# Products on different rows or columns of TensorE alternated, and products grouped by kind, in a two-branch decoder layer

### Which function is being tuned?

```python
ps = p_shift + mu_shift * (prev - p_shift)
r, k, v, wl, al = split_cols(ps, SHIFT_SIZES)           # wl, al: 64 columns each
w = w0 + tanh(wl) @ w_decay2                            # "sg" in the kernel
a = sigmoid(a0 + al @ w_iclr2)                          # "aa"
...
logf, i_pre = log_sigmoid(f_b + b_f), i_b + b_i         # 8 + 8 gate columns of h @ w_in
...
s = einsum('bhtd,bhsd->bhts', qc, kc) * w_ts            # scores, "mS"
num = einsum('bhts,bhsd->bhtd', s, vc) + w_in[..., None] * einsum('bhij,bhtj->bhti', C, qc)   # "mn"
den = sum(s, axis=-1) + w_in * einsum('bhj,bhtj->bht', n, qc)                                 # "md"
h = num / maximum(abs(den), exp(-m_t))[..., None]
```

### What does the change do?

Five pairs of steps or parts of steps are rewritten. (1) `sg` and `aa` become one step: the products of weight rows 0 to 63 and of rows 64 to 127 alternate. (2) `if` and `ii` become one step: the eight products of the forget gate, written to PSUM partitions 0 to 7, alternate with those of the input gate, now written to partitions 32 to 39. VectorE copies the latter to a new tile `iraw`, which the later gate step reads. (3) `mS` takes both heads of each pair (`e` = 0, 1), alternating. (4) In `mn` and `md` all eight quadrant products (64 rows by 64 columns of TensorE) come first, then all eight of full height; only the first pair carries the start flag. (5) Four small products with an identity in `if2` become transposes. Slots of a merged step are taken together ahead of its first product. The step list loses `aa`, and one of two `mS`.

```diff
--- before.py
+++ after.py
@@ -337,6 +337,7 @@
     k.nums, k.den2, k.Cm, k.Ct = sb("nums", (128, 4, 128)), sb("den2", (128, 4, 128)), sb("Cm", (128, 4, 65)), sb("Ct", (128, 4, 65))
     k.Cb = sb("Cb", (128, 4, 65), BF16)
     k.ga8, k.negMp, k.zero8, k.mhalf = sb("ga8", (8, 256)), sb("negMp", (8, 256)), sb("zero8", (8, 1)), sb("mhalf", (128, 1))
+    k.iraw = sb("iraw", (8, 256))
     k.gx8, k.Mx, k.Bnp, k.dd8 = sb("gx8", (8, 770)), two("Mx", (8, 257)), two("Bnp", (8, 256)), sb("dd8", (8, 2, 8))
     k.gtokp, k.decp = sb("gtokp", (128, 2, 2, 8)), sb("decp", (128, 2, 4))
     k.g3, k.gmid = sb("g3", (72, 768), BF16), sb("gmid", (8, 512), BF16)
@@ -1709,11 +1710,11 @@
 ix:0 v:0 L:0:3 ct:0:2 ig:0 cm:0:2 U:-1 rkv:1:0:0 A:0:1 L:1:2 qk:0:3 T:0:3 T:1:2 bon:0:1 Y:-2 L:0:4 sg:1:0 L:1:3 A:0:4 ct:0:3 id:0
 A:0:2 T:1:3 T:0:4 H:-1 L:0:5 zb:0:1 L:1:4 Y:-1 A:1:4 T:1:4 W:0 ip:0 T:0:5 sqy:-1:0 A:0:3 cm:0:3 m5:-1:1 rkv:1:0:1 A:1:3 T:1:5
 sqy:-1:1 var:-1:0 rkv:1:0:2 pre1:1:0 if2:0 T:0:6 L:1:5 var:-1:1 post2:-1:0 A:2:0 sq:1:0 gl:-1:0:0 mE:0:0:0 T:1:6 za:0:0 post2:-1:1
-mw:0:0 gl:-1:0:1 mS:0:0:0 mE:0:0:1 qk:1:0 mS:0:0:1 mk:0:0 aa:1:0 kk:1:0 tk:1:0 ep:1:0 ct:1:0 gl:-1:1:0 U:0 gl:-1:1:1 up:-1:0
-mn:0:0 A:1:2 pre2:1:0 mu:0:0 up:-1:1 A:2:2 gl:-1:2:1 mc:0:0 pre3:1:0 md:0:0 L:2:1 mf:0:0 H:0 rkv:1:1:1 rkv:1:1:2 sg:1:1 gl:-1:2:0
-pre1:1:1 sq:1:1 T:2:2 m4:0:0 rkv:1:1:0 L:2:2 bon:1:0 mE:0:1:0 aa:1:1 A:3:0 W:1 kk:1:1 mb:0:0 L:2:3 tk:1:1 mS:0:1:0 mk:0:1 up:-1:2
-L:3:1 U:1 T:2:3 pre2:1:1 Y:0 gl:-1:3:0 ep:1:1 gl:-1:3:1 T:2:4 mw:0:1 up:-1:3 A:1:1 L:3:2 L:2:4 T:3:2 A:2:3 A:2:4 mE:0:1:1 H:1
-L:3:3 L:2:5 T:2:5 T:3:3 mS:0:1:1 cm:1:0 out:-1:0 m5:0:0 A:2:1 out:-1:1 Y:1 A:3:2 W:2 T:2:6 T:3:4 pre3:1:1 fin:-1 mc:0:1 if:1 L:3:4
+mw:0:0 gl:-1:0:1 mE:0:0:1 qk:1:0 mS:0:0 mk:0:0 kk:1:0 tk:1:0 ep:1:0 ct:1:0 gl:-1:1:0 U:0 gl:-1:1:1 up:-1:0 mn:0:0 A:1:2 pre2:1:0
+mu:0:0 up:-1:1 A:2:2 gl:-1:2:1 mc:0:0 pre3:1:0 md:0:0 L:2:1 mf:0:0 H:0 rkv:1:1:1 rkv:1:1:2 sg:1:1 gl:-1:2:0 pre1:1:1 sq:1:1 T:2:2
+m4:0:0 rkv:1:1:0 L:2:2 bon:1:0 mE:0:1:0 A:3:0 W:1 kk:1:1 mb:0:0 L:2:3 tk:1:1 mk:0:1 up:-1:2 L:3:1 U:1 T:2:3 pre2:1:1 Y:0 gl:-1:3:0
+ep:1:1 gl:-1:3:1 T:2:4 mw:0:1 up:-1:3 A:1:1 L:3:2 L:2:4 T:3:2 A:2:3 A:2:4 mE:0:1:1 H:1 L:3:3 L:2:5 T:2:5 T:3:3 mS:0:1 cm:1:0
+out:-1:0 m5:0:0 A:2:1 out:-1:1 Y:1 A:3:2 W:2 T:2:6 T:3:4 pre3:1:1 fin:-1 mc:0:1 if:1 L:3:4
 """.split()
 
 
@@ -1802,21 +1803,14 @@
 def pe_P_sg(k, s, pr):
     pe, m, QA = k.nc.tensor, k.m, k.QA
     pe.wait_ge(*m.at("tw", "p", s))
-    pb = QA.fill(pe, "sg", s, pr)
+    sg = QA.fill(pe, "sg", s, pr)
+    aa = QA.fill(pe, "aa", s, pr)
     for b in range(2):
-        hp = 2 * pr + b
-        i = mm(pe, pb[:, b * 256:(b + 1) * 256], k.wlora[0:64, hp * 128:(hp + 1) * 128], k.ps12[0:64, :])
+        w = slice((2 * pr + b) * 128, (2 * pr + b + 1) * 128)
+        i = mm(pe, sg[:, b * 256:(b + 1) * 256], k.wlora[0:64, w], k.ps12[0:64, :])
+        j = mm(pe, aa[:, b * 256:(b + 1) * 256], k.wlora[64:128, w], k.ps12[64:128, :])
     i.then_inc(QA.full, 1)
-
-
-def pe_P_aa(k, s, pr):
-    pe, m, QA = k.nc.tensor, k.m, k.QA
-    pe.wait_ge(*m.at("tw", "p", s))
-    pb = QA.fill(pe, "aa", s, pr)
-    for b in range(2):
-        hp = 2 * pr + b
-        i = mm(pe, pb[:, b * 256:(b + 1) * 256], k.wlora[64:128, hp * 128:(hp + 1) * 128], k.ps12[64:128, :])
-    i.then_inc(QA.full, 1)
+    j.then_inc(QA.full, 1)
 
 
 def pe_P_kk(k, s, pr):
@@ -1969,25 +1963,17 @@
 
 
 def pe_P_if(k, s):
-    pe, m, QA, hT = k.nc.tensor, k.m, k.QA, k.hTp[s % 3]
+    pe, m, QA, QV, hT = k.nc.tensor, k.m, k.QA, k.QV, k.hTp[s % 3]
     if s == 0:
         pe.wait_ge(*m.at("wgl"))
     pe.wait_ge(*QA.emptied("hT", s, 3))
-    pb = QA.fill(pe, "f", s)
+    pf = QA.fill(pe, "f", s)
+    pi = QV.fill(pe, "i", s)
     for kk in range(8):
-        i = mm(pe, pb[0:8, 0:256], k.wg[:, kk, 8:16], hT[:, kk, :], start=kk == 0, stop=kk == 7)
+        i = mm(pe, pf[0:8, 0:256], k.wg[:, kk, 8:16], hT[:, kk, :], start=kk == 0, stop=kk == 7)
+        j = mm(pe, pi[32:40, 0:256], k.wg[:, kk, 0:8], hT[:, kk, :], start=kk == 0, stop=kk == 7)
     i.then_inc(QA.full, 1)
-
-
-def pe_P_ii(k, s):
-    pe, m, QV, hT = k.nc.tensor, k.m, k.QV, k.hTp[s % 3]
-    if s == 0:
-        pe.wait_ge(*m.at("wgl"))
-    pe.wait_ge(*k.QA.emptied("hT", s, 3))
-    pb = QV.fill(pe, "i", s)
-    for kk in range(8):
-        i = mm(pe, pb[0:8, 0:256], k.wg[:, kk, 0:8], hT[:, kk, :], start=kk == 0, stop=kk == 7)
-    i.then_inc(QV.full, 1)
+    j.then_inc(QV.full, 1)
 
 
 def pe_P_if2(k, s):
@@ -1995,8 +1981,8 @@
     pe.wait_ge(*m.at("ddec", "p", s))
     pb = QV.fill(pe, "gt", s)
     for m_ in range(2):
-        mm(pe, pb[:, m_ * 16:m_ * 16 + 8], k.ga8[:, m_ * 128:(m_ + 1) * 128], i8[:])
-        mm(pe, pb[:, m_ * 16 + 8:m_ * 16 + 16], k.gx8[:, 512 + m_ * 128:640 + m_ * 128], i8[:])
+        pe.transpose(pb[:, m_ * 16:m_ * 16 + 8], k.ga8[:, m_ * 128:(m_ + 1) * 128], i8[:])
+        pe.transpose(pb[:, m_ * 16 + 8:m_ * 16 + 16], k.gx8[:, 512 + m_ * 128:640 + m_ * 128], i8[:])
     mm(pe, pb[:, 32:48], k.cs["ones8"][:], k.dd8[:].rearrange("h c k -> h (c k)")).then_inc(QV.full, 1)
 
 
@@ -2066,14 +2052,15 @@
     i.then_inc(QA.full, 1)
 
 
-def pe_P_mS(k, s, m_, e):
+def pe_P_mS(k, s, m_):
     pe, m, QV = k.nc.tensor, k.m, k.QV
     t = slice(m_ * 128, (m_ + 1) * 128)
     pe.wait_ge(*m.at("PQK", s, 3))
-    pb = v4(QV.fill(pe, "S", s, m_, e))
+    pb = [v4(QV.fill(pe, "S", s, m_, e)) for e in range(2)]
     for hp in range(4):
-        i = mm(pe, pb[:, hp, :], k.QKp[sl_(e), 4 + hp, t], k.QKp[sl_(e), hp, t])
+        i, j = (mm(pe, pb[e][:, hp, :], k.QKp[sl_(e), 4 + hp, t], k.QKp[sl_(e), hp, t]) for e in range(2))
     i.then_inc(QV.full, 1)
+    j.then_inc(QV.full, 1)
 
 
 def pe_P_mw(k, s, m_):
@@ -2104,7 +2091,8 @@
         pe.wait_ge(*m.at("Cb", 2 * s + m_ - 1))
     pb = v4(QA.fill(pe, "num", s, m_))
     for hp in range(4):
-        by_head(pe, lambda r: pb[r, hp, :], lambda r: k.Cb[r, hp, 0:64], lambda r: k.qs[r, hp, :], start=True, stop=False)
+        by_head(pe, lambda r: pb[r, hp, :], lambda r: k.Cb[r, hp, 0:64], lambda r: k.qs[r, hp, :], start=hp == 0, stop=False)
+    for hp in range(4):
         for e in range(2):
             i = mm(pe, pb[sl_(e), hp, :], vx[:, m_, 2 * hp + e, 0:64], k.PTp[e][:, hp, :], start=False, stop=True)
     i.then_inc(QA.full, 1)
@@ -2118,7 +2106,8 @@
         pe.wait_ge(*m.at("Cb", 2 * s + m_ - 1))
     pb = v4(QA.fill(pe, "den", s, m_))
     for hp in range(4):
-        by_head(pe, lambda r: pb[r, hp, :], lambda r: k.Cb[r, hp, 64:65].to_broadcast([64, 64]), lambda r: k.qs[r, hp, :], start=True, stop=False)
+        by_head(pe, lambda r: pb[r, hp, :], lambda r: k.Cb[r, hp, 64:65].to_broadcast([64, 64]), lambda r: k.qs[r, hp, :], start=hp == 0, stop=False)
+    for hp in range(4):
         for e in range(2):
             i = mm(pe, pb[sl_(e), hp, :], k.ones64[:], k.PTp[e][:, hp, :], start=False, stop=True)
     i.then_inc(QA.full, 1)
@@ -2259,12 +2248,6 @@
         hp = 2 * pr + b
         i = act_f(act, k.sg_[:, b, :], pb[:, b, :], AF.Tanh, bias=k.w0h[:, hp:hp + 1], scale=0.5)
     i.then_inc(*A.frees(QA))
-
-
-def act_P_aa(k, s, pr):
-    act, m, A, QA = k.nc.scalar, k.m, k.A, k.QA
-    if s or pr:
-        act.wait_ge(*m.at("PKHb", *((s, 0) if pr else (s - 1, 1))))
     pb = v2(QA.take(act))
     for b in range(2):
         hp = 2 * pr + b
@@ -2670,10 +2653,15 @@
     tt(v, k.oA[:, h2, :], k.y[:, h2, :], k.zs[:, h2, :], ALU.mult).then_inc(*V.put("OA", "p", s, pr))
 
 
+def dve_P_if(k, s):
+    v, V, QV = k.nc.vector, k.V, k.QV
+    pb = QV.take(v)
+    cp(v, k.iraw[:], pb[32:40, 0:256]).then_inc(*V.frees(QV))
+
+
 def dve_P_ii(k, s):
     v, m, V, QV = k.nc.vector, k.m, k.V, k.QV
     Bn, M, pB, pM, gx = k.Bnp[s % 2], k.Mx[s % 2], k.Bnp[1 - s % 2], k.Mx[1 - s % 2], k.gx8
-    pb = QV.take(v)
     v.wait_ge(*V.last)
     v.wait_ge(*m.at("sp", "p", s))
     v.tensor_tensor_scan(out=Bn[:], data0=k.epsb[0:8, 2:3].to_broadcast([8, 256]), data1=k.gx8[:, 512:768], initial=pB[:, 255:256], op0=ALU.mult,
@@ -2684,7 +2672,7 @@
         v.wait_ge(*QV.filled("gt", s - 1))
         v.wait_ge(*QV.filled("fl", s - 1, 1))
         v.wait_ge(*m.at("Pg3", s - 1))
-    stt(v, k.ga8[:], pb[0:8, 0:256], k.pgate[:, 0:1], Bn[:], ALU.add, ALU.add).then_inc(*V.frees(QV))
+    stt(v, k.ga8[:], k.iraw[:], k.pgate[:, 0:1], Bn[:], ALU.add, ALU.add).then_inc(*V.put())
     v.wait_ge(*V.last)
     v.tensor_tensor_scan(out=M[:, 1:257], data0=k.zero8[:].to_broadcast([8, 256]), data1=k.ga8[:], initial=pM[:, 256:257], op0=ALU.add,
                          op1=ALU.max).then_inc(*V.put())
@@ -2766,11 +2754,12 @@
     stt(v, k.zs[:, 2 * pr:2 * pr + 2, :], k.thz[:], 1.0, pb, ALU.add, ALU.mult).then_inc(*V.frees(QV))
 
 
-def dve_P_mS(k, s, m_, e):
+def dve_P_mS(k, s, m_):
     v, m, V, QA, QV = k.nc.vector, k.m, k.V, k.QA, k.QV
-    pb = v4(QV.take(v))
-    v.wait_ge(*QA.emptied("E", s, m_, e))
-    stt(v, k.PTp[e][:], pb, 0.03125, k.Wp[e][:], ALU.mult, ALU.mult).then_inc(*V.frees(QV))
+    for e in range(2):
```

(12 more changed lines are left out.)

### What does the profiler show before the change?

The page is one execution under the profiler, slowest core; times in us unless marked ns, Lnnn a source line. Parts: engine busy times, 40 slices in busy tenths (PEclk is TensorE's granted clock), DMA queues, the critical chain, the costliest instruction groups (busy, mean ns, idle before and its releaser), DMA issues.

```text
span 1453.1 us, 45136 instructions; the slowest of 8 cores (1437.0 to 1453.1 us)
## 1 busy us (share of the span) xinstructions
PE 1179.6 (81%) x16264; PEld 946.2 (65%) x16264; DVE 945.8 (65%) x1896; ACT 778.6 (54%) x1583; POOL 196.3 (14%) x323
## 2 busy tenths in 40 slices
PE   7892466556543689999999989999999999999986
PEld 7892345435431467777777777777777777777765
DVE  0011146355543478888878888888888888888664
ACT  1000021321231687877777678678678777767452
POOL 0010014224400002020020001002002002002000
PEclk9965675656568889999999999999999999998988
DMA  8999626544314744255656475475566554654555
GB/s 214 216 211 154 151 73 87 109 103 88 117 39 153 252 133 138 70 184 181 199 188 186 140 238 175 152 248 160 152 208 194 175 188 157 184 193 138 174 155 189
DMA packets 134833, 234.90 MB, mean 162 GB/s; under 512 B 43002, under 2 KB 44347, under 8 KB 134060
## 3 DMA queue, kind: packets, MB, share of 16 engines
q1 hardware_dynamic: 130720, 210.68, 47.2%
q0 software_dynamic: 1152, 18.12, 8.7%
q10 hardware_dynamic: 2748, 3.21, 0.9%
HBM read 236.37 MB, written 31.85 MB: 185 GB/s over the span
## 4 chain that ended last, share of the span: by engine, by line
PE 61%; DVE 12%; DMA 10%; issue 7%; ACT 6%; SPq 2%; POOL 1%; DVEq 0%; ACTq 0%; POOLq 0%
PE pv L184 39%; PE pa L184 21%; DMA sb_stg<-wblk 3%; DMA sb_wr<-wblk 3%; DMA sb_wf<-w_ada 2%; DVE sb_nd L166 2%; SPq L1597 1%; ACT L193 1%; DMA y<-sb_xp 1%; DVE sb_xp L176 1%; DMA sb_XY<-n 1%; ACT sb_junk L193 1%; DVE pv L166 0%; POOL sb_Hn L166 0%; PE pa L1777 0%
## 5 line engine op out<-in xcount | busy, mean ns | idle before, releaser
L184 PE MATMUL pv<-sb_hTp,sb_wr 128*128 128x256 bf16 x1680 | 205.2, 277 | 6.2 <-ACT sb_hTp L193 1.9
L184 PEld LDWEIGHTS pv<-sb_hTp,sb_wr 128*128 128x128 bf16 x1680 | 160.9, 99 | 33.0 <-issue 9.7
L184 PE MATMUL pa<-sb_hTp,sb_wr 128*128 128x256 bf16 x1456 | 178.7, 278 | 3.3 <-DMA sb_wr<-wblk 3.2
L184 PEld LDWEIGHTS pa<-sb_hTp,sb_wr 128*128 128x128 bf16 x1456 | 140.4, 100 | 26.4 <-issue 6.0
L193 ACT ACT_TABLE_LOAD x78 | 100.1, 1283 | 38.8 <-PE pa L184 21.1
L176 DVE SCALAR_TENSOR_TENSOR sb_acc<-sb_QKr,sb_pconv,sb_acc 128x256 f32<-128x256 f32 x192 | 84.5, 481 | 12.5 <-ACT sb_acc L193 1.8
L184 PE MATMUL pv<-sb_sT,sb_wf 128*128 128x17 f32 x384 | 79.5, 366 | 6.8 <-DMA sb_wf<-w_ada 6.1
L184 PEld LDWEIGHTS pv<-sb_sT,sb_wf 128*128 128x128 f32 x384 | 79.2, 321 | 7.1 <-issue 7.1
L166 DVE TENSOR_TENSOR sb_TT<-sb_TT,pv 128x256 bf16<-128x256 bf16 x128 | 53.9, 421 | 31.7 <-PE pv L184 11.5
L193 ACT ACTIVATE sb_NN<-pa 128x512 bf16<-128x512 f32 (+1 forms) x110 | 59.4, 547 | 9.9 <-PE pa L184 9.9
L184 PE MATMUL pv<-sb_wr,sb_mg 128*128 128x256 bf16 x512 | 59.7, 276 | 3.5 <-DVE sb_mg L166 2.0
(11 more groups left out here) (565 smaller groups left out, 2921.3 us busy)
## 6 DMA issues: line engine op xcount, KB each, us to landing
sb_wr<-wblk SPq DMA_DIRECT2D x272, 512.0 KB, 4.6
wblk<-wblk_in POOLq DMA_DIRECT2D x34, 512.0 KB, 11.6
sb_stg<-wblk SPq DMA_DIRECT2D x34, 512.0 KB, 6.8
sb_wf<-w_ada SPq DMA_DIRECT2D x24, 512.0 KB, 9.8
sb_xh<-xall SPq DMA_DIRECT2D x16, 512.0 KB, 6.0
sb_xp<-xall SPq DMA_DIRECT2D x16, 512.0 KB, 5.1
y<-sb_xp SPq DMA_DIRECT2D x16, 512.0 KB, 2.8
sb_HsR<-S SPq DMA_DIRECT2D x8, 256.0 KB, 14.0
```

Source lines behind the costliest of these rows:

```text
L184: return pe.matmul(out, lhsT=lhsT, rhs=rhs, start=start, stop=stop, skip_group_check=True)
```

### How long did it take before?

| | before |
|---|---|
| median of 3 runs | 1461.27 us (1460.99 to 1465.43) |
| profiled execution | 1454.11 us |
| its span, slowest core | 1453.1 us (cores 1437.0 to 1453.1) |
| PE busy | 1179.6 us, 81% of the span |
| PE weight loads (PEld) | 946.2 us, 65% |
| DVE (VectorE) busy | 945.8 us, 65% |
| ACT (ScalarE) busy | 778.6 us, 54% |
| POOL (GpSimd) busy | 196.3 us, 14% |
| granted TensorE clock, mean of the core | 0.879 |
| chain of work that ended last, by engine | PE 61%, DVE 12%, DMA 10%, issue 7%, ACT 6% |

### Did it help?

Faster: a run takes 1.2% less time than it did.

| | before | changed |
|---|---|---|
| median | 1461.13 us (1457.57 to 1465.43) | 1442.53 us (1440.74 to 1447.95) |
| ratio, with its 95% interval | | 0.9878 (0.9840 to 0.9916) |
| span of the profiled execution, slowest core | 1453.1 us | 1440.5 us |
| PE busy | 1179.6 us | 1138.3 us |
| DVE / ACT busy | 945.8 / 778.6 us | 940.1 / 774.2 us |

The account below looks back on a forecast made before the run. The prediction took PE to bound the prompt from about 560 us on: 16, 11, 3 and 6 us, together 36 us off PE, less 10 us back, gave 26 us net and 1435 us, range 1410 to 1455 us.

Parts of the forecast that it names:

- both terms of the sum: In the whole kernel: 36 us of work off PE, less 10 us taken back, hence 26 us net.
- That PE bounds the prompt: Prompt from about 560 us on: PE sets the time, busy for 836.4 of the last 893 us.
- The work taken off PE: Over the prompt: cheaper product groups together take 36 us off PE; the small transposes give nothing visible.
- Grouping: Numerator and denominator: 16 products fall from 1.40 us to 0.9 us, 0.5 us saved 32 times, 16 us.
- The low-rank pair: Low-rank products: alternating two groups on different rows may hide half to a whole group, 0.7 us, 16 times, 11 us.
- The gate pair: Gate products, 1.04 us for each kind: 0.7 us off each of 8 pairs, 6 us.
- the score pair: Scores, 0.39 us for each half: 0.2 us off each of 16 pairs, 3 us.
- What comes back: Over the prompt: an added VectorE copy, PSUM slot waits and VectorE following less promptly take 10 us back.
- one more VectorE copy a section: In each of 8 sections: an added VectorE copy, estimated below 0.5 us each.
- the slots of the merged steps: Merged pairs need two free PSUM slots at once and hand on the first half late; part of 10 us back.
- a VectorE that is 83% busy: Prompt: VectorE, 83 percent busy, follows PE less promptly; part of the 10 us taken back.
- The rival, about 1475 us,: Alternate products don't overlap, each of 40 merged pairs waits 1 us or more for its second slot; chance 0.07 slower.

### Why the prediction held in its outcome, and where its sum was off

The forecast was 1435 us (1410 to 1455), faster with 0.86. The time is 1442.5 us against 1461.1 us before, 18.6 us off where 26 us were forecast. The main cause of the gain is that about 53 us of products went off PE; only about a third of it reached the time, because PE then idled for 25.9 us more and its clock was low for 39 us more, which costs up to 16.2 us (both from one profiled execution of each kernel). The direction and the range held, but both terms of the sum were too small. One erred by 17 us and the other by 24 us, in opposite directions, so it is partly luck that the time lies only 7.5 us from the forecast.

**That PE bounds the prompt: right at the start, and less so once it is relieved.** Before, PE was idle for 61.9 us of a prompt of 962.1 us. With numerator and denominator grouped alone, 22.7 us of PE, the time fell by only 9.1 us (ratio 0.9936, 0.9912 to 0.9961): even the first part paid 40%. PE's waits for ScalarE rose there from 14.4 to 23.1 us, with no merged step in the kernel.

**The work taken off PE: forecast 36 us, measured about 53 us.** Grouping took 0.71 us off each of 32 groups of 16 products, not 0.5 us. I had taken a floor from narrower products, 0.44 us for 16 of 64 columns, and doubled it to 0.88 us; the 16 of 128 columns took 0.69 us. The low-rank pair cost 1.06 us for both kinds, as one kind alone did, so all of the second was hidden and not two thirds. The gate pair hid 0.96 us, not 0.7; the score pair 0.33 us, not 0.2. Before, groups of two quadrant products and of two full-height products followed each other at 0.17 us; grouped, eight of a kind take 0.34 us. The Trainium skill, "TensorEngine Tiling (Array Packing)", section "Key Properties", says that a change of tiling mode drains TensorE while tiles of one mode work independently; the trace agrees, with 1.40 us for eight short groups in turn and 0.69 us for two long ones.

**What comes back: forecast 10 us, measured about 34 us (53 less 18.6).** I had put it to one more VectorE copy a section, to the slots of the merged steps and to a VectorE that is 83% busy. The copy took 0.42 us, as estimated below 0.5 us. The load of VectorE is not it: with two of its three convolution taps left out before and after, 56 us of it, the change was worth 17.8 us, no more. The slots are a real part: the waits ahead of and behind the low-rank pair and ahead of the gate pair are 4.1, 4.5 and 3.6 us, averaged over the cores, 12.2 of the 25.9 us by which PE's idle time rose. The rest is spread over many waits of up to 1.2 us for ScalarE and VectorE.

**The cause that the sum left out: the clock.** In this kernel waits that came close together went with a fall to the halved clock. In the changed kernel the low clock held for 100.8 us of the prompt instead of 61.8 us, and at one spot of the section it began 44 times in 48 against 2 before; where I looked closer, three waits of 1.60 us together came in the 3.1 us ahead of it, and a group of 16 projection products behind it took 3.46 us instead of 1.92 us. That costs up to 16.2 us, worked out as half of the added busy time at the low clock. That the waits cause it is shown by putting work into them: with 17 useless products a section, 15 us of PE work, low time fell to 67.6 us, the low stretches at the spot to 5 of 48, and the kernel took 1436.1 us (ratio 0.9814, 0.9790 to 0.9838, against 0.9878, 0.9840 to 0.9916, of the change alone). The Trainium skill, "TensorE: Matmul & The Clock Gate", section "What's actually happening", says that the clock is set by how busy PE has been recently; these rows agree. My sum priced a wait at its own length and had no term for the clock.

**What ScalarE adds.** Its norm stage, in which four sums of squares and the table loads follow each other, makes PE wait there. With these sums taken over a quarter of the row, 20 us less ScalarE work, the kernel before gained nothing (0.9992, 0.9967 to 1.0018) and the changed one took 1435.2 us (0.9806, 0.9769 to 0.9843). PE's idle time did not fall (90.9 us), time at the low clock did (69.6 us). This agrees with ScalarE's backlog as a part of the cause, working through the clock, but the interval touches that of the change alone, and it is not settled.

**The rival, about 1475 us,** needed products that don't overlap and a wait of 1 us or more in each of 40 merged pairs. Both conditions failed: the pairs overlap nearly wholly, and the three slot waits together are 12.2 us. Its price was also not worked out: 40 us more, less the 16 us that grouping was forecast to save, would be about 1485 us.

**Alternation itself gives nothing here.** With the pairs kept together but written one kind after the other the kernel took 1443.8 us (0.9879, 0.9843 to 0.9915), the same as alternated. What the merging gives is that the two kinds stand next to each other; what the alternation gives is 3.5 us of PE in the gate pair, which the time does not show.

What stays open: whether the idle time would be gone without the slots of the merged steps, since no run took the slots apart from their neighbourhood, and why grouping alone, which has no such slots and only 6 low stretches at that spot, paid no more than 40%. The four small transposes were not run by themselves.

### What carries over to other kernels?

Put TensorE products of one tile shape together, and pair work on different halves of the array by placing it side by side; in this kernel the exact interleaving did not matter. When TensorE's work shrinks in a tightly coupled pipeline, expect only a part of it in the time (here 40% of 22.7 us and 35% of 53 us), and look not only at the new waits but at the granted clock right behind them. Where short waits cluster and the clock falls behind them, try work that keeps TensorE busy: here 15 us of it cost nothing and paid.

### What did the runs show of the hardware that I had not expected?

- Products on other rows or columns start ahead of products written before them. Written as four records on rows 0 to 63 and then four on rows 64 to 127, they started in pairs 13 to 43 ns apart. The gate products, on two groups of columns, joined after four products of the first kind (0.43 us). The Trainium skill, "TensorE: Matmul & The Clock Gate", section "The mechanism", says that matmuls start and end strictly in program order; the starts in this trace differ from it, and the measurement decides.
- Two float32 groups of low-rank products on different rows took 1.13 us together and 1.13 us for one.
- Low-clock time over the prompt went from 61.8 to 100.8 us when PE's idle time went from 6.4% to 9.3% of the prompt. In the section looked at, the waits ahead of the fall were of 0.83, 0.32 and 0.45 us.
